# Convolution in four phases, from inputs loaded once and tap tables turned in DRAM

## The edit

The GLU's result is written to DRAM in four phases (token mod 4), each phase a row of its own. Partition 4c+s of the convolution's input X4 then holds phase s of channel c, once, for all eight chunks at the same time; an output phase is a product with 9 or 8 steps of one token in the phase's row, 512 columns wide, and 34 tables replace the 8 of a channel group. The tables are the old ones with their rows rotated: they are written to DRAM by 32 copies in stages G1 to G4 (five blocks of zeros in G0), and a chunk's 34 come in one load. The samples stand in a tile of their own (XSV) and get products of 32 columns beside the main ones, into a bank of their own. A chunk has four units in place of five, of 512 columns; its fifth place is left for the samples' eviction. The last two state inputs move from the convolution into GB, and the last local run behind them; GpSimd's casting loads of gate b's weights move behind the carry of tile 3, half 1.

```diff
@@ order of the state inputs and local runs @@
-SSM_IN |= {("U1", 9): (2, 0), ("U1", 17): (2, 1), ("U1", 25): (2, 2), ("C", 0): (2, 3)}
-SSM_IN |= {("C", 4): (3, 0), ("C", 8): (3, 1), ("C", 13): (3, 2), ("C", 17): (3, 3)}
-SSM_IN |= {("C", 22): (4, 0), ("C", 26): (4, 1), ("C", 31): (4, 2), ("C", 35): (4, 3)}
+SSM_IN |= {("U1", 10): (2, 0), ("U1", 17): (2, 1), ("U1", 25): (2, 2), ("C", 0): (2, 3)}
+SSM_IN |= {("C", 5): (3, 0), ("C", 10): (3, 1), ("C", 16): (3, 2), ("C", 21): (3, 3)}
+SSM_IN |= {("C", 28): (4, 0), ("C", 32): (4, 1), ("GB", 1): (4, 2), ("GB", 2): (4, 3)}
-RUN_STEP |= {("C", 8 + l): (3, 0, l) for l in range(1, 5)}
-RUN_STEP |= {("C", 17 + l): (3, 1, l) for l in range(1, 5)}
-RUN_STEP |= {("C", 26 + l): (4, 0, l) for l in range(1, 5)}
-RUN_STEP |= {("C", 35 + l): (4, 1, l) for l in range(1, 5)}
+RUN_STEP |= {("C", 10 + l): (3, 0, l) for l in range(1, 5)}
+RUN_STEP |= {("C", 21 + l): (3, 1, l) for l in range(1, 5)}
+RUN_STEP |= {("C", 32 + l): (4, 0, l) for l in range(1, 5)}
+RUN_LAST = ("GB", 3)
...
@@ buffers @@
-    gsc = K.dscr("gsc", [D, GPITCH], BF16)
-    sgsc = K.dscr("sgsc", [D, NSEQ * SROW], BF16)
+    crot = K.dscr("crot", [NCH, 128, NTAP * 128], BF16)
+    gsc = K.dscr("gsc", [4, D, NPH], BF16)
+    XSV = K.sb("XSV", [128, 32, 10 * NSEQ], BF16)
-    X4 = K.sb("X4", [128, 2, 10852], BF16)
+    X4 = K.sb("X4", [128, 32, XPITCH], BF16)
+    GLT = K.sb("GLT", [128, NCH, 32], BF16)
+    GLS = K.sb("GLS", [128, NCH, 4, 2 * NSEQ], BF16)
...
+    def tap_slot(c):
+
+        if c in (0, 2, 4):
+            return view(CVN, 6 * NTOT, [(128, NTAP), (1, 128)])
+        if c in (1, 3, 6):
+            return view(WSL, 0, [(128, NTAP), (1, 128)])
+        return view(X4, 0 if c == 5 else 12 * XPITCH, [(128, NTAP), (1, 128)])
+
+    def tap(c, v, jj):
+
+        return tap_slot(c)[:, v, 32 * jj:32 * jj + 32]
 
...
@@ def glu_store @@
-            SP.dma_start(out=gsc[128 * c:128 * c + 128, GOFF + TOK0[t]:GOFF + TOK0[t] + npr],
-                         in_=GL[:, c, 0:npr]).then_inc(*gl_out[c].inc())
-            if t == LAST:
-                SP.dma_start(out=sgsc[128 * c:128 * c + 128, :],
-                             in_=GLUS[:, c, :, :].rearrange("p s r -> p (s r)")).then_inc(*gl_out[c].inc())
+            h0 = TOK0[t] // 4
+            SP.dma_start(out=gsc[:, 128 * c:128 * c + 128, h0:h0 + npr // 4].rearrange("s p h -> p s h"),
+                         in_=GL[:, c, 0:npr].rearrange("p (s h) -> p s h", s=4)).then_inc(*gl_out[c].inc())
...
-        def x4_load(c, part):
-
-            xv, xsv = x4(c)
-            if part == 0:
+        def x4_load(g):
+
+            for c in XGROUPS[g]:
                 SP.wait_ge(*AT["gl", LAST, c])
-            if c >= 2:
-                SP.wait_ge(*P_CV.at(0, 5 * (c - 2) + (1 if part == 0 else LAST)))
-            elif c == 0 and part == 0:
-                SP.wait_ge(*P_SI.at(1, 7))
-            o, n = (0, X4CUT) if part == 0 else (X4CUT, 2092 - X4CUT)
+            c0, c1 = XGROUPS[g][0], XGROUPS[g][-1] + 1
             for s in range(4):
-                src = gsc[128 * c:128 * c + 128, s + o:s + o + n].rearrange("(j c) t -> c j t", c=32)
-                SP.dma_start(out=xv[s:128:4, :, o:o + n], in_=src).then_inc(*x4_in[part][c % 2].inc())
-                if part == 1:
-                    src = sgsc[128 * c:128 * c + 128, s:s + 621].rearrange("(j c) t -> c j t", c=32)
-                    SP.dma_start(out=xsv[s:128:4], in_=src).then_inc(*x4_in[part][c % 2].inc())
-            AT["x4", c, part] = x4_in[part][c % 2].last()
+                SP.dma_start(out=X4[s:128:4, 4 * c0:4 * c1, 4:XPITCH],
+                             in_=gsc[s, 128 * c0:128 * c1, :].rearrange("(j c) t -> c j t", c=32)).then_inc(*x4_in[g].inc())
+            for c in XGROUPS[g]:
+                AT["x4", c] = x4_in[g].last()
+
+        def samples_move():
+
+            SP.wait_ge(*D_GLU.at(LAST, 7))
+            SP.wait_ge(*P_SI.at(1, 7))
+            for s in range(4):
+                for jj in range(4):
+                    SP.dma_start(out=XSV[s:128:4, jj:32:4, 8 * NSEQ:10 * NSEQ],
+                                 in_=GLS[32 * jj:32 * jj + 32, :, s, :]).then_inc(*gs_in.inc())
+            AT["gs"] = gs_in.last()
+
+        def taps_zero():
+
+            SP.wait_ge(*AT["cw", 0])
+            SP.wait_ge(*G_SET.at(0, S_ZERO))
+            for v in TAP_ZEROS:
+                SP.dma_start(out=crot[:, :, 128 * v:128 * v + 128].rearrange("c p m -> p c m"),
+                             in_=view(WPE, 0, [(128, NCH), (1, 128)])).then_inc(*cw_out.inc())
+
+        def taps_turn(i):
+
+            h, s, p = i // 16, i // 4 % 4, i % 4
+            if i == 0:
+                SP.wait_ge(*AT["cw", 1])
+            carry, q = divmod(p - s - 2, 4)
+            a0 = 0 if s < 2 else 1
+            v, n = TAP_ROW[s] - a0 - carry, min(8, 9 + carry)
+            SP.dma_start(out=crot[4 * h:4 * h + 4, p:128:4, 128 * v:128 * (v + n)].rearrange("c p m -> p c m"),
+                         in_=cwsc[h][q:128:4, :].rearrange("p (c m) -> p c m", c=4)[:, :, 0:128 * n]).then_inc(*cw_out.inc())
+            AT["crot"] = cw_out.last()
+
+        def taps_load(c, *free):
+
+            for f in free:
+                SP.wait_ge(*f)
+            place = ("s0", "s1", "wb")[c % 3]
+            SP.dma_start(out=tap_slot(c), in_=crot[c].rearrange("p (v m) -> p v m", m=128)).then_inc(*w_in[place].inc())
+            AT["taps", c] = w_in[place].last()
...
@@ SyncE, GLU stages @@
+                if (t, k) == (0, 3):
+                    taps_zero()
+                if t > 0:
+                    taps_turn(8 * (t - 1) + k)
...
@@ SyncE, second input stage and convolution @@
+            if i == 0:
+                samples_move()
...
+                SP.wait_ge(*P_CST.at(0, 1))
+                SP.wait_ge(*AT["gs"])
+                SP.wait_ge(*AT["us", 1])
+                taps_load(0, AT["crot"])
+                for g in range(2):
+                    x4_load(g)
             if i == 16:
-                load("s0", ("cw", 0), cwsc[0], P_U.at(0, 16 + 15), AT["cw", 0])
+                for g in range(2, 4):
+                    x4_load(g)
                 for t in (2, 3, 4):
                     us_store(t, 0)
-            if i in (6, 18):
-                x4_load(i // 18, 0)
-                x4_load(i // 18, 1)
-        load("s1", ("cw", 1), cwsc[1], P_U.at(0, 47), AT["cw", 1])
+        taps_load(1, P_U.at(0, 47))
         for t in (2, 3, 4):
             us_store(t, 1)
         for k in range(40):
             if k > 0:
                 after_ssm_in("C", k - 1)
-            if k % 5 in (1, LAST) and k < 30:
-                x4_load(k // 5 + 2, k % 5 // LAST)
+            for c, after in ((2, 4), (3, 9), (4, 14), (5, 14), (6, 19), (7, 29)):
+                if k == after:
+                    taps_load(c, P_CV.at(0, k))
...
@@ GpSimd @@
+        scan_carry(0, 0)
+        scan_carry(0, 1)
+        scan_carry(1, 0)
+        POOL.wait_ge(*P_SI.at(1, 7))
+        POOL.dma_start(out=XSV[:, :, 0:8 * NSEQ], in_=sconv_ph.rearrange("p (q n) -> p q n", q=32)).then_inc(*hist_in.inc())
         AT["hist"] = hist_in.last()
-        for t in range(3):
-            scan_carry(t, 0)
-            scan_carry(t, 1)
+        scan_carry(1, 1)
+        scan_carry(2, 0)
+        scan_carry(2, 1)
         scan_carry(3, 0)
-        cast("s0", ("in", 8), P_CV.at(0, 19))
         scan_carry(3, 1)
+        cast("s0", ("in", 8), P_CV.at(0, 34))
+        cast("s1", ("in", 9))
         scan_carry(4, 0)
         cast("s2", ("bout", 1), P_SI.at(4, 7))
-        cast("s1", ("in", 9), P_CV.at(0, 39))
         scan_carry(4, 1)
         cast("s0", ("bout", 0), P_GB.at(0, 19))
         cast("s1", ("in", 7), P_GB.at(0, 39))
...
-        def conv(c, t):
-            nt = NT_OF[t]
-            ns, npr = new_tokens(t)
-            if t < 2:
-                PE.wait_ge(*AT["x4", c, t])
-            if t == 0:
-                if c % 4 == 0:
-                    PE.wait_ge(*AT["w", ("cw", c // 4)])
-            cw = PLACE["cw", c // 4].rearrange("p (n g m) -> p n g m", n=16, g=8)
-            xv, xsv = x4(c)
-            b = bank(("cv", 0, 5 * c + t))
-            for g in range(8):
+        def conv(c, ph):
+
+            if ph == 4:
+                return
+            b = bank(("cv", 0, 5 * c + ph))
+            if ph == 0:
+                bank(("cv", 0, 5 * c + 4))
+                PE.wait_ge(*AT["x4", c])
+                PE.wait_ge(*AT["taps", c])
+            if c == 0 and ph == 1:
+                PE.wait_ge(*AT["hist"])
+                PE.wait_ge(*AT["gs"])
+            a0 = 0 if ph < 2 else 1
+            for a in range(a0, 9):
                 for jj in range(4):
                     op = slice(32 * jj, 32 * jj + 32)
-                    lhsT = cw[:, 4 * (c % 4) + jj, g, :]
-                    if t == LAST:
-                        rs = xsv[:, jj, :]
-                        rs = bass.AP(rs.tensor, rs.offset + 4 * g, [rs.ap[0], [SROW, NSEQ], [1, TC]])
```

(123 more changed lines are left out.)

18 lines of the change are left out of this document (3 added, 15 removed).

## What the kernel has to compute

```python
proj = x @ w_in + b_in            # columns: u | cg (2 x 1024) | gate_a | gate_b
gate_a, gate_b = sigmoid(proj[..., o2:o3]), sigmoid(proj[..., o3:])
y, h_re, h_im = s5_scan(u, h0_re, h0_im, ...)          # 64 groups, 64 complex states each
z = gelu(y)
pa = (z * sigmoid(z @ w_glu + b_glu)) @ w_a_out
glu = cg[..., :1024] * sigmoid(cg[..., 1024:])
hist = concatenate([conv_buf, glu], axis=1)            # 30 rows of history before the new ones
new_buf = hist[:, -30:]
cv = causal_depthwise_conv(hist, conv_w, conv_b)       # 31 taps, each channel by itself
cv = silu(layer_norm(cv, conv_ln_g, conv_ln_b))
pb = cv @ w_b_out + b_b_out
mix = (gate_a * pa + gate_b * pb) @ w_o + b_o
x = layer_norm(ALPHA * x + mix, ...)
x = layer_norm(ALPHA * x + squared_relu_mlp(x), ...)
```

## The kernel as it stood

| What | Before |
|---|---|
| Median of three runs | 1508.9 us |
| The profiled execution | 1505.51 us, span 1504.5 us |
| PE busy | 1268.9 us, 84% of the span |
| DVE, ACT, POOL busy | 886.1, 474.6, 435.9 us |
| Granted TensorE clock, slowest core | 0.935 |
| Moved by DMA | 164.25 MB |
| First matmul of the convolution; first after it (gate b) | 357.4; 481.47 us |
| First product of the layer norm's statistics | 489.0 us |
| First product of BO | 573.6 us |
| Casting load of a weight block (POOLq), issue to landing | 9.8 us |
| Table of the state input (ACTq), issue to landing | 9.7 us |

### Profiler output for the unedited kernel

The page is one execution under the profiler, slowest core; times in us unless marked ns, Lnnn a source line. Parts: engine busy times, 40 slices in busy tenths (PEclk is TensorE's granted clock), DMA queues, the critical chain, the costliest instruction groups (busy, mean ns, idle before and its releaser), DMA issues.

```text
span 1504.5 us, 29988 instructions; the slowest of 8 cores (1479.2 to 1504.5 us)
## 1 busy us (share of the span) xinstructions
PE 1268.9 (84%) x11027; PEld 699.2 (46%) x11060; DVE 886.1 (59%) x1640; ACT 474.6 (32%) x839; POOL 435.9 (29%) x622
## 2 busy tenths in 40 slices
PE   3667788777459888999689997898999999999984
PEld 2336544464335434555554544454445445444442
DVE  6774476755436888686214798876332343336776
ACT  3336333222223577246544001223104104203231
POOL 4448166666777830000000000000000360002233
PEclk9889899898889989999999999999999999999997
DMA  9745732387896311245892351002212103103112
GB/s 256 169 103 150 182 88 96 123 229 222 226 281 210 68 41 29 57 137 208 233 225 43 113 155 56 28 1 56 57 36 50 29 9 76 29 1 85 61 77 74
DMA packets 67196, 164.25 MB, mean 109 GB/s; under 512 B 15199, under 2 KB 40991, under 8 KB 58701
## 3 DMA queue, kind: packets, MB, share of 16 engines
q1 hardware_dynamic: 59565, 113.86, 25.0%
q0 software_dynamic: 4752, 34.83, 12.8%
q10 hardware_dynamic: 2736, 13.63, 2.5%
HBM read 159.86 MB, written 38.72 MB: 132 GB/s over the span
## 4 chain that ended last, share of the span: by engine, by line
PE 58%; DVE 17%; issue 9%; DMA 6%; ACT 5%; SPq 3%; DVEq 1%; POOL 0%; ACTq 0%; POOLq 0%
PE PS L1262 18%; PE PS L1280 16%; PE PS L1271 8%; PE PS L1469 4%; PE PS L1294 4%; PE PS L1344 2%; DMA X<-sgsc 2%; DMA HJ<-hbsc 1%; SPq L853 1%; DVE R L2277 1%; DMA WSL<-winsc 1%; ACT L1526 1%; PE PS L1319 1%; DVE ST L2260 1%; ACT CVN L1526 1%
## 5 line engine op out<-in xcount | busy, mean ns | idle before, releaser
L1280 PE MATMUL PS<-WSL,H 128*128 128x512 bf16 x1063 | 236.0, 382 | 11.7 <-DVE H L2235 8.8
L1067 POOL DMA_DIRECT2D WSL<-wall x25 | 14.0, 560 | 673.7 <-PE PS L1280 250.9
L1271 PE MATMUL PS<-XB,WSL 128*128 128x440 bf16 (+1 forms) x800 | 167.3, 365 | 32.1 <-ACT G L1526 12.0
L1526 ACT ACTIVATE H<-PS,VECS 128x432 bf16<-128x432 f32 (+1 forms) x160 | 98.3, 622 | 304.3 <-PE PS L1262 304.3
L1280 PEld LDWEIGHTS PS<-WSL,H 128*128 128x128 bf16 x1088 | 106.7, 98 | 140.5 <-issue 15.0
L2311 DVE TENSOR_TENSOR R<-PS,R 128x512 f32<-128x512 f32 x136 | 94.0, 691 | 119.6 <-PE PS L1280 119.6
L2235 DVE TENSOR_TENSOR H<-H 128x432 bf16<-128x432 bf16 (+1 forms) x160 | 73.2, 468 | 125.0 <-ACT H L1526 124.4
L1271 PEld LDWEIGHTS PS<-XB,WSL 128*128 128x128 bf16 x800 | 78.5, 100 | 111.3 <-issue 47.4
L1262 PE MATMUL PS<-X,WSL 128*128 128x432 bf16 (+1 forms) x640 | 123.1, 354 | 5.6 <-DVE X L2291 5.6
L1262 PE MATMUL PS<-X,WS 128*128 128x432 bf16 (+1 forms) x640 | 119.6, 347 | 0.0
L1271 PE MATMUL PS<-XB,W 128*128 128x440 bf16 (+1 forms) x480 | 103.3, 370 | 7.5 <-DVE GL L1997 7.5
(11 more groups left out here) (225 smaller groups left out, 2040.2 us busy)
## 6 DMA issues: line engine op xcount, KB each, us to landing
WSL<-wall POOLq DMA_DIRECT2D x25, 1024.0 KB, 9.8
WSL<-winsc ACTq DMA_DIRECT2D x11, 1024.0 KB, 9.7
X<-gsc SPq DMA_DIRECT2D x32, 303.0 KB, 6.8
XS<-xp SPq DMA_DIRECT2D x15, 512.0 KB, 9.2
R<-xp SPq DMA_DIRECT2D x15, 512.0 KB, 5.4
yp<-R SPq DMA_DIRECT2D x15, 512.0 KB, 2.7
X<-gsc SPq DMA_DIRECT2D x32, 220.0 KB, 7.3
WA<-winsc SPq DMA_DIRECT2D x5, 1024.0 KB, 6.2
```

What stands on the lines that cost most here:

```text
L1271: ins = MM(shifts(b, t), lhsT=wm[:, kc, o4 * 128:(o4 + 1) * 128], rhs=x[:, kc], start=(kc == 0), stop=(kc == 7))
L1280: ins = MM(PS[:, b, :], lhsT=cols(act, 128 * r, 128)[:, kc, :], rhs=wm[:, kc, :], start=(kc == 0 and bias is None), stop=(kc == 7))
L1526: return ACT.activation(out=out, in_=in_, func=func, bias=bias, scale=scale)
```

## Forecast, written ahead of the run

The prediction took the convolution as bound by input loads and issue, not arithmetic, with POOL's carries stopping most of the gain: 1508.9 - 15 (earlier gate) + 19 (work behind it) - 8 (second input stage) = 1504.9, predicted 1505 us, range 1488 to 1521.

## Measured

The edit cost 4.2% of the run time.

The changed kernel took 1578.53 us (median of four runs, 1564.66 to 1581.13) against 1511.39 us for the kernel before on the same chip: a ratio of 1.0419, 95% interval 1.0377 to 1.0460. The profiled execution's slowest core had a span of 1575.0 us. Medians in this document are over all runs of a kernel and ratios leave disturbed runs out; in the profile of the last experiment cores 4 to 7 had a lower clock, so only its cores 0 to 3 are read.

The account below looks back on a forecast made before the run.

Parts of the forecast that it names:

- The work of the change lies in the convolution and the head of gate b.: Whole kernel: effects counted only from the convolution, 357 to 481 us, onward; GLU stages add nothing to the sum.
- The 220-byte pieces and the table copies could cost about 10 us, as the way to the slower side.: GLU stages: phase stores and 32 table turns delay them about 10 us, giving 1523; slower by over 1% had chance 0.17.
- The shifted loads of the convolution's inputs leave its path.: Convolution: each chunk's rows, loaded four times over in 12 transfers, become one copy in four phases.
- The convolution alone would fit in about 95 us and could end 30 us earlier.: Convolution, 357 to 481 us: without standing for input loads and issue, it could end near 450 us.
- The extra 5 to 15 us allowed for the short sample products: Convolution: samples take 272 short groups where there were 64, perhaps 5 to 15 us more.
- The 39.3 us of issue waits that the prediction read as standing time: Convolution: the engine was said to stand for input loads and issue, beside 70 and 14 us of products.
- Gate b's weights wait for the carry of tile 3, half 1, and with two short waits gone it ends earlier.: Head of gate b: carry ends about 457 us, not 466; weights 10 us later; gate products start some 15 us earlier.
- Two state inputs and a local run behind the gate cost 26 us from its start to the first statistics.: Gate b: statistics start near 467 + 26 = 493 us, 489 before, giving back the 15 us and 4 more.
- The wait for the second input's table: Behind gate b: the second state input's table is loaded only after the first, about 10 us.
- the run at 12: Behind gate b: the last local run is 16 DVE operations of 0.72 us, 12 us.
- Lighter traffic and fewer issue gaps in the second input stage save about 8 us.: Second input stage: lighter traffic and fewer issue gaps should save about 8 us.

Follow-up runs that it names:

- the last experiment: Changed kernel without table copies, with 880-byte GLU stores, state inputs and local runs back at their earlier units: 1517.57 us, ratio 1.0035.

## Review

### Why the prediction was wrong

The forecast was 1505 us, no change within 1%; the measured time was 1578.5 against 1511.4, a ratio of 1.0419. The main cause is the size of the pieces in which the GLU's result is stored. A phase's share of a tile is 110 numbers, 220 bytes, where the kernel before stored 880 bytes at a time, so that each of the 40 stores has 512 pieces in place of 128. They stand in the queue that also carries the input rows and the state input's tables, and TensorE waited for these tables 24.6 us ahead of the convolution in place of 2.1. With the stores in pieces of 880 bytes and all else as changed, the ratio was 1.0146 (1534.9 us), 41 us less, and that wait 6.2 us. With pieces of 220 bytes alone put into the kernel before, in twice as many transfers, the ratio was 1.0140 (1535.9 us), the wait 13.9 us, and the convolution started 29.9 us later.

- **The work of the change lies in the convolution and the head of gate b.** This step failed, and it made the forecast miss. The prediction summed what happens from 357 us on and put the GLU stages at nothing in its sum, though the change moves its costs there. In the median of the cores the convolution started 44.6 us later, at 394.2 in place of 349.6, of the 69.7 us by which the span grew. With small pieces and table copies both out it started at 342.2.
- **The 220-byte pieces and the table copies could cost about 10 us, as the way to the slower side.** The mechanism was named, and its size was short by more than four times. The two together cost 49 us by the ratios (1.0419, and 1.0092 with both out). The small pieces cost 41 us of it, or 32 where there are no table copies; the table copies cost 18 us, or 8 where the pieces are large. So part of the loss needs both. That the queue would be loaded could be seen beforehand: in these stages it was busy for 41% of 16 engines' time with 17,302 packets, and the change added 15,360 by the stores, 5,120 by the blocks of zeros and 4,096 by the turned copies, of up to 2 KB each. At the same time per packet that is more than twice the share; it came to 76%. But the share does not give the delay. With the small pieces out and the table copies in, it was 54.6% and the convolution started 4.9 us late; with the small pieces alone it was 52.3% and the start 29.9 us late. What went with the delay is TensorE's wait for the tables: 2.1 us before, 2.1 with both out, 6.2 with the small pieces out, 11.7 with the table copies out, 13.9 with the small pieces alone, 24.6 in the changed kernel (means of the eight cores). Why small stores delay the other transfers more than the table copies do is open. The Trainium skill ("DMA: Bandwidth & Descriptors", Specifications) gives 512 bytes as the smallest transfer at full rate. The traces agree in the direction: over the GLU stages the kernel before kept the queue's engines busy for 35.9% of 260 us with 28.8 MB, and for 53.5% of 286 us with 29.3 MB once its stores were in pieces of 220 bytes.
- **The shifted loads of the convolution's inputs leave its path.** Right. The DMA packets of that stretch fell from 23,155 to 13,213 and the bytes from 31.6 to 21.0 MB, and the 28.7 us of waits for inputs are gone.
- **The convolution alone would fit in about 95 us and could end 30 us earlier.** Wrong. From its first product to the end of its last one it took 119.6 us in place of 123.9, with two state inputs fewer in it. The extra 5 to 15 us allowed for the short sample products hold: TensorE was busy for 90 us in place of 82. But the waits for inputs, 25 us in the mean of the cores, and for the state input's tables, 9.5, gave way to 18 us for evictions, which the prediction did not have, and waits that show no cause grew from 6 to 12 us. With the small pieces and table copies out these terms were the same (88 us busy, 18 for evictions, 11 without cause), so the DMA load of the GLU stages is not behind them. What makes the evictions late was not taken apart. The 39.3 us of issue waits that the prediction read as standing time were those of the weight loads, which overlap the products; the products themselves stood 4.2 us for issue on that core.
- **Gate b's weights wait for the carry of tile 3, half 1, and with two short waits gone it ends earlier.** The first half is right: the weights were issued 0.5 us after the carry's end and gate b followed when they landed, 8 us later. The second half failed: the local runs stand later in the convolution's order, and on the slowest core the waits ahead of tile 3's carries became 8.2 and 8.3 us where they had been none and 3.4. From the convolution's start the carry ended after 115.7 us (394.2 to 509.9) in place of 104.6 (349.6 to 454.2). With the small pieces and table copies out and the state inputs and local runs back at their old places in the convolution (the last two inputs at its end), these waits were none and 1.3 us on one core, the carry ended 7.6 us earlier and the statistics started 9.2 us earlier than with the changed order (medians of four cores). The time changed from a ratio of 1.0092 to 1.0035, with intervals that overlap a little.
- **Two state inputs and a local run behind the gate cost 26 us from its start to the first statistics.** The sum came out: 25.9 us from gate b's first product to the first one of the statistics, in place of 7.4. Its terms did so less, and that is luck. The wait for the second input's table was put at 10 us and was 4.98, the run at 12 and took about 10, and the units of gate b and the products of the state inputs around them made up the rest. With the two inputs back at the end of the convolution the kernel took 1571.6 us, not told apart by its time (ratio 1.0391, interval 1.0338 to 1.0445), and the stretch from the carry's end to the statistics fell from 36.0 to 28.9 us. The changed kernel's slowest core shows the links in the chain of waits (L1326 gate b, L1374 the state input, L2099 and L2102 the run, L1417 the statistics):

```profile
525.60 8.15 DMA WSL<-wall
...
534.00 4.42 PE PS L1326 x16
538.42 0.88 PE PS L1374 x32
539.37 4.98 DMA WSL<-winsc
...
544.83 1.61 PE PS L1374 x32
...
548.78 0.47 DVE PS L2099
...
557.89 0.57 DVE XH L2102
...
558.71 0.53 PE PS L1417
```

- **Lighter traffic and fewer issue gaps in the second input stage save about 8 us.** Not seen in the changed kernel. With small pieces and table copies out the convolution did start 7.4 us earlier than before (342.2 against 349.6), so a gain of that size is there once the queue is free; which part of the change brings it was not taken apart.

### What to carry to other kernels

A layout that makes a load contiguous often makes the store behind it scattered: count the pieces on both sides, and in the stage where they fall, before counting bytes. Here stores that nobody waited for delayed loads of the same queue that everybody waited for: a load of the input landed after 22.5 us in place of 4.6. In the stage that receives the new traffic read the landing times and who waits for them; the share of busy DMA engines alone did not rank these kernels. Work moved behind a new wait (here weights behind a carry, state inputs behind the weights) should be walked through link by link: here a carry that ended 11 us later behind the convolution's start, 8 us until the weights had landed, and 26 us in place of 7 to the statistics took more than the shorter convolution gave.

### What the runs showed of the hardware

In the kernel before, its 40 GLU stores put into pieces of 220 bytes in place of 880 (80 transfers, the same bytes and places) took the hardware queue over the GLU stages from 12,658 to 28,773 packets with nearly the same bytes (28.8 and 29.3 MB), and from 35.9% of 16 engines' time over 260 us (39 to 299) to 53.5% over 286 us (39 to 325). A store's landing went from 2.1 to 5.4 us, and that of a 512 KB load of the input, issued by the same engine, from 4.6 to 11.1 us.

Two kernels with nearly the same share of busy engines from 30 to 345 us had different delays: table copies with large stores 54.6%, a load of the input landing after 7.0 us, the convolution 4.9 us late; small stores alone 52.3%, 11.1 us, 29.9 us late.

The changed kernel's convolution also shows what short products cost on TensorE. On its slowest core a step of four 128x32 products of 512 columns side by side started 0.219 us after the one ahead of it; with one group of four products of 32 columns in between it was 0.242 us, with two 0.267 (medians, at a mean granted clock of 0.87 in that stretch). The 272 short groups so cost about 0.024 us each, an estimate of 6.5 us in all from these spacings, beside the 7 us by which TensorE's busy time grew (82.1 to 89.5, medians of the cores).
